# HGRN sample slot: state products, values, keys, scores and output on all 128 rows and columns of the array, zero filled

### What does this kernel compute?

```python
def _hgrn2(q, logf, v, S0, chunk):
    k = -jnp.expm1(logf)
    ...
    def step(S, inp):
        qc, lfc, kc, vc = inp
        G = jnp.cumsum(lfc, axis=1)
        diff = G[:, :, None] - G[:, None, :]
        decay = jnp.where(causal[None, :, :, None, None], jnp.exp(jnp.minimum(diff, 0.0)), 0.0)
        A = jnp.einsum('bthk,btjhk,bjhk->bhtj', qc, decay, kc)
        o_intra = jnp.einsum('bhtj,bjhv->bthv', A, vc)
        o_inter = jnp.einsum('bthk,bhkv->bthv', qc * jnp.exp(G), S)
        GL = G[:, -1]
        kdec = kc * jnp.exp(GL[:, None] - G)
        S_new = jnp.exp(GL)[..., None] * S + jnp.einsum('bjhk,bjhv->bhkv', kdec, vc)
        return S_new, o_intra + o_inter
...
    h = _rms(x, norm_g) * (1 + scale[:, None]) + shift[:, None]
    proj = jnp.dot(h, w_in) + b_in
    hq, hf, hi, hz, mu, mz, mo, mi, mf = jnp.split(proj, SPLIT_IDX, axis=-1)
    f = lb + (1.0 - lb) * jax.nn.sigmoid(hf.astype(F32))
    ...
    o_h, S_new = _hgrn2(qh, logf, vh, S_h.astype(F32), chunk)
    y_h = _head_rms(o_h, hgrn_norm_g) * jax.nn.silu(hz.astype(F32))
    ...
    mix = jnp.concatenate([y_h, y_m], axis=-1).astype(x.dtype)
    out = x + gate[:, None] * jnp.dot(mix, w_out)
```

### What was edited?

The left operand of the state products becomes a zero-filled 128x16x128 array with one block for each sample sequence: GpSimd writes it in four pieces instead of one, on the 64 partitions that carry tokens, and TensorE waits for each piece; each product then takes all 128 rows. The values, keys and scores of the sample slot are made for 128 token columns instead of 64; the last 64 of them lie past the end, for the keys on columns set to zero at the start, and for the values mostly on the next block of features, whose results nothing reads; the output product takes 128 rows, for which VectorE sets the lower half of the score tile to zero in each sample slot. The rest moves buffers to make room. The number of matmuls stays the same.

```diff
@@ -88,7 +88,8 @@

-        hT = sbt("hT", [128, 8, 2112], BF16)
+        hTp = sbt("hT", [128, 8 * 2112 + 64], BF16)
+        hT = hTp[:, 0:8 * 2112].rearrange("p (k t) -> p k t", k=8)
         mixT = sbt("mixT", [128, 16, 2112], BF16)
@@ -343,15 +344,15 @@
         mark_k = AR.off
-        kexp = AR.alloc(64, (8, 128), BF16); Sout = AR.alloc(128, (128,), F32)
-        rowm8 = AR.alloc(64, (8,), BF16)
-        AR.off = mark_k + 1024
+        kexp = AR.alloc(128, (16, 128), BF16); Sout = AR.alloc(128, (128,), F32)
         mark_r = AR.off
...
         oneb = AR.alloc(128, (240,), BF16)
-        xst = AR.alloc(128, (64,), F32); mP = AR.alloc(4, (32,), F32)
+        mP = AR.alloc(4, (32,), F32)
+        mark_d = AR.off + 8
+        xst = AR.alloc(128, (64,), F32)
         badaT = AR.alloc(128, (24,), F32); siluT = AR.alloc(128, (8, 17), BF16)
@@ -378,7 +379,7 @@
         scratch = mixT[:, 8:16, :].rearrange("p a b -> p (a b)")
-        kt2 = [scratch[:, i * 2112:(i + 1) * 2112] for i in range(2)]
+        kt2 = [scratch[:, 0:2176], scratch[:, 14720:16896]]
         rbf = scratch[:, 4224:8448].bitcast(F32)
@@ -497,8 +498,10 @@
                 e.wait_ge(s["Us_p"], 4 * h)
-            e.tensor_tensor(out=kexp, in0=kdtok2[m % 2][0:64, 0, :].unsqueeze(1).to_broadcast([64, 8, 128]),
-                            in1=rowm8.unsqueeze(2).to_broadcast([64, 8, 128]), op=ALU.mult).then_inc(s["kx_g"])
+            for rnd in range(4):
+                b = slice(4 * rnd, 4 * rnd + 4)
+                e.tensor_tensor(out=kexp[0:64, b, :], in0=kdtok2[m % 2][0:64, 0, :].unsqueeze(1).to_broadcast([64, 4, 128]),
+                                in1=rowmask[:, b].unsqueeze(2).to_broadcast([64, 4, 128]), op=ALU.mult).then_inc(s["kx_g"])

         def pool_h_Sdec(e, h):
@@ -511,11 +514,13 @@
         def pool_h(e):
...
             pool_g(e)
+            e.memset(kexp, 0.0)
+            e.memset(hTp[:, 8 * 2112:8 * 2112 + 64], 0.0)
+            for i in range(2):
+                e.memset(kt2[i][:, 2112:2176], 0.0)
             e.memset(oneb, 0.0).then_inc(s["consts"])
...
             e.wait_ge(s["ld_rm"], 16)
-            e.tensor_tensor(out=rowm8, in0=rowmask[:, 0:8], in1=rowmask[:, 8:16], op=ALU.add).then_inc(s["rm8_g"])
-            e.wait_ge(s["rm8_g"], 1)
             for h in range(8):
@@ -575,10 +580,11 @@
             for b in range(rnd * 4, rnd * 4 + 4):
-                rows = slice(32 * (b // 8), 32 * (b // 8) + 32)
-                ins = e.matmul(bU[:, (b % 4) * 128:(b % 4 + 1) * 128], lhsT=kexp[rows, b % 8, :], rhs=vtok2[m % 2][rows, 0, :], start=True, stop=True)
+                if b == 4 * rnd and rnd:
+                    e.wait_ge(s["kx_g"], 4 * h + rnd + 1)
+                ins = e.matmul(bU[:, (b % 4) * 128:(b % 4 + 1) * 128], lhsT=kexp[:, b, :], rhs=vtok2[m % 2][:, 0, :], start=True, stop=True)
                 if b == 0:
-                    ins._wait_ge(s["kx_g"], h + 1)
+                    ins._wait_ge(s["kx_g"], 4 * h + 1)
                 elif b == 4 * rnd:
@@ -618,12 +624,12 @@
         def pe_h_hi(e, n):
...
             h, u, tok0, T, sample = h_unit(n)
-            rows, nch = (64, 1) if sample else (128, 4)
+            nch = 1 if sample else 4
             bank = h_bank_of("hi", n)
...
                 for k in range(8):
-                    ins = e.matmul(bank[0:rows, i * 128:(i + 1) * 128], lhsT=hT[:, k, tok0 + i * 128:tok0 + i * 128 + rows], rhs=wq2[h % 2][:, k, 1, :],
-                                   start=(k == 0), stop=(k == 7))
+                    t = k * 2112 + tok0 + i * 128
+                    ins = e.matmul(bank[:, i * 128:(i + 1) * 128], lhsT=hTp[:, t:t + 128], rhs=wq2[h % 2][:, k, 1, :], start=(k == 0), stop=(k == 7))
                     if i == 0 and k == 0:
@@ -631,12 +637,12 @@
         def pe_h_kdT(e, n):
...
             h, u, tok0, T, sample = h_unit(n)
-            rows, nch = (64, 1) if sample else (128, 4)
+            nch = 1 if sample else 4
             bank = h_bank_of("kdT", n).bitcast(BF16)
...
             for i in range(nch):
-                ins = e.transpose(out=bank[0:rows, i * 128:(i + 1) * 128], in_=kt2[h % 2][:, tok0 + i * 128:tok0 + i * 128 + rows], identity=identb)
+                ins = e.transpose(out=bank[:, i * 128:(i + 1) * 128], in_=kt2[h % 2][:, tok0 + i * 128:tok0 + i * 128 + 128], identity=identb)
                 if i == 0:
@@ -660,7 +666,7 @@
                 e.wait_ge(s["Sbb_a"], ph + 1)
-                e.matmul(bO[:, 0:64], lhsT=vtok[0:64, 0, :], rhs=ATm[0:64, 0, 0:64], start=True, stop=False)._wait_ge(*first_at)
+                e.matmul(bO[:, 0:64], lhsT=vtok[:, 0, :], rhs=ATm[:, 0, 0:64], start=True, stop=False)._wait_ge(*first_at)
                 for b in range(16):
@@ -668,10 +674,10 @@
         def pe_h_A(e, n):
...
             h, u, tok0, T, sample = h_unit(n)
-            rows, nch = (64, 1) if sample else (128, 4)
+            cols, nch = (64, 1) if sample else (128, 4)
             for i in range(nch):
-                ins = e.matmul(bS[0:rows, i * 128:i * 128 + rows], lhsT=kt2[h % 2][:, tok0 + i * 128:tok0 + i * 128 + rows],
-                               rhs=qt2[n % 2][:, i * 128:i * 128 + rows], start=True, stop=True)
+                ins = e.matmul(bS[:, i * 128:i * 128 + cols], lhsT=kt2[h % 2][:, tok0 + i * 128:tok0 + i * 128 + 128],
+                               rhs=qt2[n % 2][:, i * 128:i * 128 + cols], start=True, stop=True)
                 if i == 0:
@@ -1030,13 +1036,14 @@
             if u == 1 and h:
-                e.wait_ge(s["kx_g"], h)
+                e.wait_ge(s["kx_g"], 4 * h)
             e.tensor_copy(out=kdtok2[n % 2][0:rows, 0:nch, :],
...
         def dve_h_At(e, n):
...
             if n % 5 == 4:
+                e.memset(ATm2[n % 2][64:128, 0, 0:64], 0.0)
                 e.tensor_tensor(out=ATm2[n % 2][0:64, 0, 0:64], in0=bS[0:64, 0:64], in1=smask, op=ALU.mult)._wait_ge(s["A_p"], n + 1).then_inc(s["At_v"])
```

More of the change, by code:

```diff
@@ L329, in build_nc @@
         sems("qv_v kdt_v At_v mixr_v S_v Ss_v G_v kt_v hbv_v")
-        sems("kx_g Sdec_g mixn_g rm8_g")
+        sems("kx_g Sdec_g mixn_g")
         AR.reset()
@@ L1247, in build_nc @@
         t1s2 = [AR.alloc(128, (64,), F32) for _ in range(2)]
+        junk3 = AR.alloc(128, (256,), BF16)
         assert AR.off <= mark_r
@@ L1250, in build_nc @@
         smz2 = [smz0, AR.alloc(128, (2, 512), BF16)]
-        STm4 = AR.alloc(128, (4, 128), BF16); junk3 = AR.alloc(128, (256,), BF16)
-        assert AR.off <= mark_f
-        AR.off = mark_f
+        STm4 = AR.alloc(128, (4, 128), BF16)
+        assert AR.off <= mark_d
+        AR.off = mark_d
         extS = AR.alloc(128, (2, 16, 8), BF16); muXs = AR.alloc(128, (2, 64), BF16); mu32 = AR.alloc(128, (2, 64), F32)
```

### What does the profiler show before the change?

How to read it: one execution, slowest core, us unless ns; L and a number is a source line. 1 busy time by engine, 2 the same in 40 slices (tenths; PEclk the granted TensorE clock), 3 DMA queues, 4 the chain that set the end, 5 groups by cost and what they waited for, 6 DMA issues and landing times.

```text
span 925.3 us, 17852 instructions; the slowest of 8 cores (915.6 to 925.3 us)
## 1 busy us (share of the span) xinstructions
PE 808.6 (87%) x6699; PEld 486.1 (53%) x6699; DVE 613.5 (66%) x1299; ACT 513.7 (56%) x1008; POOL 265.7 (29%) x413
## 2 busy tenths in 40 slices
PE   1288998989898999898898899889988998889996
PEld 0234655655655556564565466546654665344442
DVE  4176567777766766875777667766776676465555
ACT  2277766666969687665556455645564554222222
POOL 2162011222251314234444323441344253201000
PEclk9999999999999999999999999999999999999999
DMA  8997423534383645433555424542363676645452
GB/s 161 203 270 136 65 50 92 97 92 97 95 176 87 137 87 134 107 118 94 141 116 137 116 83 114 127 123 86 104 126 109 131 157 144 186 143 172 142 173 94
DMA packets 80581, 116.18 MB, mean 126 GB/s; under 512 B 5554, under 2 KB 63454, under 8 KB 78832
## 3 DMA queue, kind: packets, MB, share of 16 engines
q1 hardware_dynamic: 68528, 88.29, 31.8%
q0 software_dynamic: 10816, 26.24, 18.6%
q10 hardware_dynamic: 1152, 0.52, 0.2%
HBM read 105.46 MB, written 35.81 MB: 153 GB/s over the span
## 4 chain that ended last, share of the span: by engine, by line
PE 56%; DVE 18%; ACT 11%; DMA 7%; issue 6%; POOL 2%; SPq 0%; ACTq 0%; DVEq 0%; POOLq 0%
DMA arena<-xp 4%; PE bC L2336 3%; PE bC L560 3%; PE bD L2336 3%; PE bA L1585 3%; PE bB L2336 3%; PE bA L2336 3%; DVE mixT L933 3%; PE bB L1585 3%; PE bA L560 2%; PE bD L560 2%; PE bD L1585 2%; PE bB L560 2%; DMA oCs<-arena 2%; PE bC L1585 2%
## 5 line engine op out<-in xcount | busy, mean ns | idle before, releaser
L2026 DVE SCALAR_TENSOR_TENSOR arena<-arena,gbc,bUT 128x514 f32<-128x514 f32 x60 | 44.7, 746 | 52.9 <-PE bUT L1683 52.9
L2036 DVE SCALAR_TENSOR_TENSOR arena<-arena,gbc,bUT 128x512 f32<-128x512 f32 x64 | 47.5, 742 | 31.0 <-PE bUT L1699 31.0
L500 POOL TENSOR_TENSOR arena<-arena 64x1024 bf16<-64x1024 bf16 x8 | 15.1, 1885 | 179.6 <-DVE arena L1034 179.6
L1888 ACT ACTIVATE arena<-arena 128x256 bf16<-128x256 f32 x64 | 26.7, 417 | 68.2 <-DVE arena L2030 68.2
L1566 POOL TENSOR_TENSOR arena<-arena 128x4 f32<-128x4 f32 (+1 forms) x20 | 18.8, 942 | 120.6 <-DVE arena L2092 120.6
L560 PE MATMUL bC<-hT,wbuf 128*128 128x512 bf16 (+1 forms) x216 | 48.1, 362 | 3.2 <-DVE hT L220 1.6
L1503 POOL CAST arena<-arena 128x512 bf16<-128x512 f32 x64 | 39.2, 613 | 38.0 <-DMA arena<-sC 37.9
L508 POOL TENSOR_TENSOR arena<-arena 128x2048 f32<-128x2048 f32 (+1 forms) x10 | 29.2, 2919 | 72.8 <-DVE arena L1056 72.8
L560 PE MATMUL bA<-hT,wbuf 128*128 128x512 bf16 (+1 forms) x200 | 43.6, 356 | 7.1 <-DVE hT L220 2.5
L1535 POOL TENSOR_TENSOR mixT<-arena 128x512 bf16<-128x512 f32 (+1 forms) x40 | 38.4, 984 | 33.2 <-DVE arena L2257 33.1
L824 ACT ACTIVATE arena<-arena 128x128 bf16<-128x128 f32 x128 | 42.8, 393 | 4.3 <-DVE arena L1007 3.9
(11 more groups left out here) (508 smaller groups left out, 2251.3 us busy)
## 6 DMA issues: line engine op xcount, KB each, us to landing
arena<-sC SPq DMA_DIRECT2D x64, 256.0 KB, 3.0
oCs<-arena SPq DMA_DIRECT2D x64, 256.0 KB, 3.2
mixT<-rsd SPq DMA_DIRECT2D x8, 1056.0 KB, 7.2
wbuf<-xp SPq DMA_DIRECT2D x16, 512.0 KB, 3.8
wbuf<-w_h POOLq DMA_DIRECT2D x12, 512.0 KB, 7.8
ohs<-arena SPq DMA_DIRECT2D x6, 1024.0 KB, 5.2
arena<-xp SPq DMA_DIRECT2D x10, 512.0 KB, 12.1
hT<-w_out POOLq DMA_DIRECT2D x8, 512.0 KB, 9.1
```

Source lines behind the costliest of these rows:

```text
L2026: e.scalar_tensor_tensor(out=Cst, in0=Cst, scalar=gbc[:, 4 * (j - 1) + i, hm:hm + 1], in1=U, op0=ALU.mult, op1=ALU.add)._wait_ge(s["mU_p"] ...
L2036: e.scalar_tensor_tensor(out=Cin[r % 3], in0=Cin[r % 3], scalar=gbc[:, 16 + b, hm:hm + 1], in1=bUT.rearrange("p (a b) -> p a b", a=2)[:, : ...
```

### How long did it take before?

| | |
|---|---|
| time, median of 3 runs | 929.52 us (925.37 to 936.12) |
| the profiled execution's own time; its span on the slowest core | 926.91 us; 925.3 us |
| spans of the 8 cores in it | 915.6 to 925.3 us |
| granted TensorE clock, mean by core | 0.977 to 0.986 of full speed |
| TensorE (PE), matmuls | 808.6 us, 87%, 6,699 instructions |
| TensorE, weight loads (PEld) | 486.1 us, 53% |
| VectorE (DVE) | 613.5 us, 66% |
| ScalarE (ACT) | 513.7 us, 56% |
| GpSimd (POOL) | 265.7 us, 29% |
| chain that ended last, by engine | PE 56%, DVE 18%, ACT 11%, DMA 7%, issue 6%, POOL 2% |

### What happened to the run time?

The kernel now needs 1.0% less time.

The changed kernel takes 917.26 us (median of 4 runs, 914.91 to 919.53); the kernel before takes 928.22 us (median of 4 runs, 925.37 to 936.12). The ratio is 0.9897, with a 95% interval of 0.9862 to 0.9933: the change makes the kernel about 1% faster, some 9.6 us.

A forecast was written before the change was run, and what follows sets the result against it. TensorE was taken to set the time where the change acts. Rounds 6.1 us and slot 4 us make 10 us; VectorE and ScalarE give some back, leaving 8.5 us: 921 us, range 913 to 930.

The forecast's parts named there:

- the array's shape: On TensorE, state rounds and sample slot: dropping the price of shape changes saves 10 us together, of which 8.5 us is taken.
- the first piece: GpSimd's one write of 1.89 us becomes four of about 1 us; the first comes 0.9 us earlier, costing next to nothing.
- an edge of shape: On TensorE, eight gate matmuls take 1.83 us before a state round, 1.73 us before a full-size group: 0.10 us.
- 0.2 us for a round: Each state round on TensorE loses 0.09 us inside and 0.10 us at its edge, 0.19 us.
- 10 us of edges: Over eight heads on TensorE: 6.1 us from the state rounds and 4 us from the sample slot, together 10 us.
- the limit up to the end of the next head's first unit: From the sample slot to there, TensorE sets the time, busy 16.00 of 16.00 us; VectorE 10.79, ScalarE 11.15.
- the sample slot's values, keys, scores and output: Sample slot on TensorE: value products fall from 0.56 to 0.47 us; with edges 0.5 us a head, 4 us in all.
- the 6.1 us counted for them: State rounds on TensorE: 0.19 us a round, four rounds in eight heads, make 6.1 us.
- the four pieces and the clearing of the score tile: GpSimd's pieces come ahead of their rounds, VectorE's clearing falls into its wait for scores; both cost next to nothing.
- The prediction's way to a slower kernel: GpSimd's further 2 us a head beside VectorE: all 16 us on the chain gives 935.5 us; over 1% slower, chance 0.05.
- the key product of 5.22 us: VectorE's key product took 5.22 us in one place; cited for the risk of GpSimd's further 2 us a head beside VectorE.

### Why was the prediction about right in its size, and what it left out?

It forecast 921 us, 8.5 us saved, all from the array's shape; measured were 917.26 us and, by the ratio, 9.6 us. **There are two main causes.** With the sample slot's products put back on 64 rows and columns, and everything else of the change kept, the stretch of the HGRN stage from the second head's first key product to the last state round grew from 295.1 to 300.2 us: 5.1 us are the shapes. With nothing but one wait added to the kernel before, which lets VectorE's key product of the third head (its multiply that makes half of a head's decayed keys) start ahead of GpSimd's multiply of the mixed output, the same stretch fell from 304.95 to 301.1 us and the kernel took 923.05 us (ratio 0.9954): 3.9 us are one collision of the two engines. The two together are 9.0 of the 9.85 us by which the stretch shortened. From the third head on, where the cores agree, the same comparison gives 4.0 us for the collision, 4.5 us for the shapes and 0.7 us for neither.

**The last 0.7 us go with the four pieces of the left operand, from which the prediction had expected no gain.** It saw that the first piece comes 0.9 us earlier and counted no gain from it. In the last head TensorE stood waiting for this operand: in the kernel before, the first round there waited 1.26 us for GpSimd's one write of 1.88 us and started 8.13 us after that head's first-half key product, on every core. In the changed kernel it starts at 7.28 us on every core, and with all shapes undone and the pieces kept at 7.28 to 7.65 us, with 0.41 us of waiting on the core shown. From that key product to the last round it is 49.54 us before and 48.79 us with the shapes undone. Timelines, before (core 5) and with the shapes undone (core 1):

```profile
379.67 1.88 POOL L500 TENSOR_TENSOR arena<-arena 64x1024 bf16<-64x1024 bf16 x1 [14.20 <-DVE arena L1034]
381.61 0.39 PE L579 MATMUL bUT<-arena 32*128 32x128 bf16 x4 [1.26 <-POOL arena L500]
```

```profile
375.10 5.86 POOL L503 TENSOR_TENSOR arena<-arena,rowmask_s 64x512 bf16<-64x512 bf16 x4 [14.21 <-DVE arena L1042]
376.18 0.39 PE L587 MATMUL bUT<-arena 64*128 64x128 bf16 x4 [0.41 <-POOL arena L503]
```

This is read from the traces; no run changed the pieces alone.

**That an edge of shape costs about 0.1 us was right, and so was 0.2 us for a round.** The prediction read it from gate passes of 1.73 and 1.83 us and rounds of 0.33 us, but put the 1.83 us on the pass ahead of a round. It is the pass behind the change of shape that grows: with the rounds alone on 64 rows, the pass ahead of the first round took 1.73 us and those behind a round 1.83 us. The sum is the same. After the change the passes beside rounds take 1.73 us and an undelayed round 0.22 us, and with the products on 64 rows instead of 128 the 1.83 and 0.33 us are back, the same as on 32 rows. So it is not the number of rows that costs but that it is another one than the neighbour's: of four products 0.11 us inside and 0.10 us on the pass behind. The Trainium skill, TensorEngine Tiling (Array Packing), section Key Properties, says that a change of the tiling mode, and not of the tile alone, drains TensorE; the traces agree that such a change costs time, those 0.11 and 0.10 us, and do not show what TensorE does in it.

**How much of it lies on the path was mis-sized.** The prediction counted 10 us of edges and let 8.5 us through; 5.1 us came through. It took TensorE for the limit up to the end of the next head's first unit, because TensorE was busy for 16.00 of 16.00 us there. But busy to the end is not on the path to the end. The timelines of core 5 show it at the start of the fifth head, before and then after, with the start of the fourth round, of the scores and of the state products of the prompt behind it:

```profile
267.67 0.39 PE L579 MATMUL bUT<-arena 32*128 32x128 bf16 x4
...
269.08 0.38 PE L673 MATMUL bS<-arena,mixT 128*128 128x128 bf16 x4
...
269.45 0.40 PE L606 MATMUL bUT<-arena 128*128 128x128 bf16 x4
```

```profile
262.24 0.39 PE L585 MATMUL bUT<-arena 128*128 128x128 bf16 x4
...
263.33 0.38 PE L679 MATMUL bS<-arena,mixT 128*128 128x128 bf16 x4
...
264.12 0.40 PE L612 MATMUL bUT<-arena 128*128 128x128 bf16 x4 [0.40 <-DVE arena L1040]
```

Counted from that head's first-half key product (250.89 us before, 246.34 us after), the fourth round starts 0.88 us sooner (16.78 against 15.90), the scores 1.20 us sooner (18.19 against 16.99), and the state products only 0.78 us sooner (18.56 against 17.78). The 0.32 us of the fourth round and the output are won and lost again, since VectorE can begin its own chain (values, states, copy of the keys) only when the value projection is done, and that chain now ends after TensorE's own work. The waits of TensorE for that copy went from 4.2 us in 11 places to 7.3 us in 16 (waits of TensorE, 120 to 430 us: in total, times, longest; before, then after):

```profile
PE bUT L606 <- DVE arena L1034: 4.2, 11, 0.5
```

```profile
PE bUT L612 <- DVE arena L1040: 7.3, 16, 1.4
```

What sets the length of heads 4 to 7 is one step further on, and the chain of waits hides it inside the length of a VectorE instruction. Once VectorE has added the last round, GpSimd multiplies the states by their decay for 3.60 us. The second-half key product starts while that runs, and it ends 1.15 us after it, in each of heads 4 to 7, on every core and in all eight kernels. Timelines of the slowest core in the fourth head, before and then after:

```profile
228.14 3.60 POOL L508 TENSOR_TENSOR arena<-arena 128x2048 f32<-128x2048 f32 x1 [9.16 <-DVE arena L1056]
230.59 2.30 DVE L933 SCALAR_TENSOR_TENSOR mixT<-arena 128x1088 bf16<-128x1088 f32 x1
```

```profile
223.50 3.60 POOL L511 TENSOR_TENSOR arena<-arena 128x2048 f32<-128x2048 f32 x1 [6.30 <-DVE arena L1063]
225.73 2.51 DVE L939 SCALAR_TENSOR_TENSOR mixT<-arena 128x1088 bf16<-128x1088 f32 x1
```

Counted from the first-half key product of the fifth head, the decay starts at 18.32 us before and at 17.54 us after, 0.78 us sooner; with the rounds alone undone it starts at 18.05 us, with the slot's other products alone undone at 17.70 us, with both undone at 18.32 us. These 0.78 us, the 0.51 us that the rounds give back and the 0.16 us of the other products are the heads' own differences in length (0.76, 0.5 and 0.15 us), so only what brings VectorE's last add forward is saved. The product itself starts 0.98 us sooner and gives 0.2 us of it back by taking 2.51 us instead of 2.30.

The rest of the gain was lost further up: the second gate pass waits for VectorE to free its bank (1.90 instead of 1.73 us), and a round waits for the states' add (0.38 instead of 0.22 us).

**That the sample slot's values, keys, scores and output are worth 4 us was wrong in the same way.** Undone alone they gave back 1.5 us of the stretch, and the state rounds alone 3.9 us of the 6.1 us counted for them.

**That the four pieces and the clearing of the score tile cost next to nothing was right.** With all shapes undone and both of them kept, heads 4 to 7 take 163.65 us against 163.6 us. The pieces take 4.03 us in seven of the heads and 5.86 us in one, instead of 1.89, and what they touch shows only in single lines: one scan of VectorE beside them took 1.51 us where 1.21 us are usual. The prediction's way to a slower kernel, 16 us of GpSimd's work on the path, did not happen.

**The step that was missing is the order of two engines.** The prediction saw the key product of 5.22 us in the chain and took it for a danger of more GpSimd work. It was a loss already there, and open to be won: in the second and the last head the same product takes 1.28 us, in heads 4 to 7 2.30 us. TensorE's gain moved VectorE's sequence 0.2 us forward against GpSimd's (the masking of the scores began 0.30 us after GpSimd's decay of the states, then 0.10 us after it), and 0.2 us decided over 4 us. The reverse is shown too: in the changed kernel 0.68 us of dummy work ahead of the product made it 4.91 us long and the stretch 4.2 us longer. With either half of the shapes undone that distance was still 0.10 us (183.40 to 183.50, 183.38 to 183.48), and with both undone 0.30 us (182.62 to 182.92), so either half alone would have turned the order; that is read from those starts, as these three kernels had the wait as well. The Trainium skill, SBUF — State Buffer, section Who interferes with whom, says of the port pair that VectorE and GpSimd share: "Issue order, not op shape, decides who blocks." This trace agrees: the product takes 5.29 us when it starts 0.06 us after the multiply and 1.32 us when it starts 0.14 us ahead of it.

The misses have opposite signs, 3.4 us too much for the shapes against 3.9 us of the collision and some 0.7 us of the pieces not seen at all. That the sum came out near the measured one is luck.

### What carries over to other kernels?

Products on part of the array between full-size ones cost a change of shape going in and one coming out (0.11 us and 0.10 us here), and zero filling them cost TensorE nothing here, where the columns streamed stayed the same (0.22 us for four products on 128 rows, 0.33 us on 64); but count only the edges ahead of the point where another engine starts its own chain, which is read from where the chain of waits leaves TensorE, not from TensorE's busy share. When an operation of VectorE in the chain is several times longer in one place than in its other places, look at what GpSimd started just before it, since the chain of waits books the standing still as VectorE's own work: a wait that gives VectorE the first turn may be worth nearly as much as the change that was planned (3.9 us against 5.1 us here). Here some 1.2 us of the product's 2.51 us are such standing still in each of heads 4 to 7 (an estimate, 2.51 less the 1.28 us of the undisturbed product); no run tried to win them. And where a change is worth less than the scatter of whole runs, measure its stage by marks on every core.

### What did the runs show of the hardware?

- VectorE's key product (two inputs and one output in the on-chip memory) and GpSimd's multiplies do not share time, they exclude each other for a whole instruction. Beside a multiply of 4.20 us, started 0.06 us earlier, the product took 5.29 us, and beside one started 0.45 us earlier 4.91 us; where it went first it took 1.32 us, and the multiply 5.26 us. Behind GpSimd's decay of the states, a multiply of 3.60 us and other operands, it behaved alike. Whenever it came second it ended 1.15 us after the multiply.
- The cost of an edge does not depend on the rows: four products on 32 and on 64 rows both take 0.33 us with their edge, and the pass behind them 1.83 us.
- The time from the last state round to the end differs between the cores of one execution by up to 10 us (492.1 to 502.3 us), while the stretch of 305 us ahead of it differs by 0.8 us. The whole time is that of the slowest core, and so the 3.9 us that the rounds gave back in the stage did not show in four runs.
